# Strips and y of mixer A at other places of the transfer queue, and the next unit's queries copied one chunk later

**Profile.** One profiled execution on the slowest core, in us unless ns is written; L12 is line 12 of the kernel. 1 busy time (PEld: TensorE's weight loads), 2 busy tenths in 40 slices (PEclk: granted clock), 3 DMA queues, 4 the chain that ended last, 5 costly groups with the idle time before them and its releaser, 6 DMA issues.

```text
span 1647.2 us, 28427 instructions
## 1 busy us (share of the span) xinstructions
PE 1600.6 (97%) x9289; PEld 1409.9 (86%) x9289; DVE 1242.6 (75%) x2619; ACT 932.6 (57%) x1969; POOL 409.8 (25%) x554
## 2 busy tenths in 40 slices
PE   8999999999999999999999999999999999999997
PEld 7888888898788888899988888888887888888997
DVE  7877777777567777888877778777774777788874
ACT  8656656566456666433466565655555566664333
POOL 1633343333121210000144434344321222000000
PEclk9999999999999999999999999999999999999998
DMA  6232233322423222344432333223343322223443
GB/s 231 84 100 89 94 97 101 101 89 79 162 95 111 90 99 100 96 154 154 161 115 81 103 97 99 94 86 104 97 138 107 105 90 90 96 96 116 129 141 115
DMA packets 77510, 180.68 MB, mean 110 GB/s; under 512 B 9408, under 2 KB 13792, under 8 KB 70640
## 3 DMA queue, kind: packets, MB, share of 16 engines
q1 hardware_dynamic: 76960, 178.99, 33.0%
q10 hardware_dynamic: 432, 0.55, 0.1%
q0 software_dynamic: 32, 0.08, 0.0%
HBM read 163.25 MB, written 11.62 MB: 106 GB/s over the span
## 4 chain that ended last, share of the span: by engine, by line
PE 49%; issue 26%; POOL 16%; DVE 4%; ACT 2%; DMA 1%; POOLq 1%; DVEq 0%; SPq 0%; ACTq 0%
PE ps_proj L714 9%; PE ps_proj L715 9%; PE ps_proj L716 9%; POOL w_raw L2258 4%; POOL w_raw L2255 4%; POOL w_raw L2253 4%; POOL w_raw L2256 3%; DVE w_lo L1557 1%; PE ps_o L995 1%; PE ps_o L999 1%; PE ps_o L1000 1%; PE ps_o L824 1%; PE ps_s L799 1%; PE ps_s L984 1%; PE ps_s L983 1%
## 5 line engine op out<-in xcount | busy, mean ns | idle before, releaser
L1557 DVE TENSOR_TENSOR w_lo<-w_raw,w_hi 128x512 fp32r<-128x512 f32 (+1 forms) x528 | 445.7, 852 | 116.9 <-ACT w_hi L1094 112.3
L1094 ACT ACTIVATE w_hi<-w_raw 128x512 fp32r<-128x512 f32 (+1 forms) x528 | 377.6, 725 | 227.1 <-DVE w_raw L1926 76.1
L714 PE MATMUL ps_proj<-act_hi,w_hi 128*128 128x512 f32 x704 | 277.9, 395 | 0.0
L715 PE MATMUL ps_proj<-act_lo,w_hi 128*128 128x512 f32 x704 | 275.8, 392 | 0.0
L716 PE MATMUL ps_proj<-act_hi,w_lo 128*128 128x512 f32 x704 | 275.5, 391 | 0.0
L2253 POOL TENSOR_TENSOR w_raw<-w_raw 128x128 f32<-128x128 f32 x112 | 67.0, 599 | 396.6 <-DMA w_raw<-w 396.6
L716 PEld LDWEIGHTS ps_proj<-act_hi,w_lo 128*128 128x128 f32 x704 | 132.7, 189 | 28.6
L714 PEld LDWEIGHTS ps_proj<-act_hi,w_hi 128*128 128x128 f32 x704 | 133.2, 189 | 25.0
L715 PEld LDWEIGHTS ps_proj<-act_lo,w_hi 128*128 128x128 f32 x704 | 133.1, 189 | 24.4
L1159 ACT ACTIVATE probs<-probs,nmax 128x128 f32<-128x128 f32 (+3 forms) x128 | 72.2, 564 | 141.6 <-DVE nmax L1629 141.6
L1094 ACT ACTIVATE arena<-ps_t 128x512 fp32r<-128x512 f32 (+4 forms) x168 | 74.6, 449 | 135.6 <-PE ps_t L771 84.9
(11 more groups left out here) (376 smaller groups left out, 4515.0 us busy)
## 6 DMA issues: line engine op xcount, KB each, us to landing
w_raw<-w SPq DMA_DIRECT2D x322, 256.0 KB, 3.0
w_raw<-w SPq DMA_DIRECT2D x51, 1024.0 KB, 4.9
temp<-temp SPq DMA_DIRECT2D x72, 64.0 KB, 4.2
strips_tables<-ext SPq DMA_DIRECT2D x16, 256.0 KB, 3.9
temp<-xT SPq DMA_DIRECT2D x16, 256.0 KB, 4.4
xs<-xy SPq DMA_DIRECT2D x16, 256.0 KB, 4.4
temp<-xs SPq DMA_DIRECT2D x16, 256.0 KB, 4.1
strips_tables<-ext SPq DMA_DIRECT2D x16, 224.0 KB, 4.0
```

Of the source, the lines that this page charges most:

```text
L714: pe.matmul(dst, wh, act_hi[:, k, :], start=start, stop=False)
L715: pe.matmul(dst, wh, act_lo[:, k, :], start=False, stop=False)
L1094: return nc.scalar.activation(dst, src, ACT.Copy, scale=scale)
L1557: return nc.vector.tensor_tensor(dst, src, hi, ALU.subtract)
```

**Old kernel.**

| what | value |
|---|---|
| median of three runs | 1650.17 us |
| the profiled execution | 1649.05 us |
| its span | 1647.2 us |
| TensorE (PE) busy | 1600.6 us (97%) |
| VectorE (DVE) / ScalarE (ACT) / GpSimd (POOL) busy | 75% / 57% / 25% |
| granted TensorE clock, mean | 0.994 of full speed |
| TensorE's turns (line 771) waiting for VectorE's copy of the turn before | 28.3 us in 32 waits, longest 2.8 |
| DMA | 180.68 MB, 110 GB/s |

**Computes.**

```python
D_MODEL, SEQ, DEPTH, CHUNK, HEAD_DIM = 2048, 512, 2, 64, 64   # A: 16 heads; B: 16 query heads, 2 key heads
def hybrid_layer(x, norm_g, w_in, rel_bias, sinks, w_out, cos, sin):
    h = rmsnorm(x, norm_g)
    proj = jnp.einsum('bsd,de->bse', h, w_in)
    aq, ak, av, ag, bq, bk, bv, bg = jnp.split(proj, SPLITS, axis=-1)
    ya = chunk_relbias_attention(aq, ak, av, rel_bias) * jax.nn.silu(ag)   # 9-chunk band, bias by distance
    yb = swa_sink_gqa(apply_rope(bq), apply_rope(bk), bv, sinks) * jax.nn.silu(bg)
    return x + jnp.einsum('bse,ed->bsd', jnp.concatenate([ya, yb], axis=-1), w_out)

def reference(x, ...):
    for l in range(DEPTH):
        x = hybrid_layer(x, ...)
    return rmsnorm(x, final_norm_g)
```

**Modification.** The load of chunk 4 of the next unit and of chunks 5 and 6 are issued ahead of `keep_y` and no longer behind it; the strips are issued behind chunk 17 (chunk 1 of the next unit) and no longer behind chunk 19. On ScalarE and VectorE the two parts of the next unit's queries are copied at points 11 and 12, no longer at 10 and 11; the high part of the keys stays at 12, the low part at 13.

```diff
+Y_BEHIND = 7
+STRIPS_BEHIND = 17
...
-HI_Q_AT, LO_Q_AT, HI_K_AT, LO_K_AT = 10, 11, 12, 13
+HI_Q_AT, LO_Q_AT, HI_K_AT, LO_K_AT = 11, 12, 12, 13
...
                 load_strips(L, 0)
+                for j in range(4, Y_BEHIND):
+                    load_in(T, L, 1, j)
                 with sp.Fori(1, PAIRS - 1) as u:
-                    for j in range(4, 20):
+                    for j in range(Y_BEHIND, Y_BEHIND + 16):
                         load_in(T, L, u, j)
+                        if j == STRIPS_BEHIND:
+                            load_strips(L, u)
                     for par in range(2):
                         sp.sem_inc(w_in[par], 32)
-                    load_strips(L, u)
                     keep_y(L, u - 1)
-                for j in range(4, 16):
+                for j in range(Y_BEHIND, 16):
                     load_in(T, L, PAIRS - 1, j)
```

**Outcome.** The edit saved 1.6% of the run time.

The kernel takes 1624.78 us, the median of four runs (1622.79 to 1625.51), beside 1650.78 us, now also of four, for the kernel before on the same chip: a ratio of 0.9838, 95% interval 0.982 to 0.9856. The profiled execution took 1622.79 us; its span fell from 1647.2 to 1620.2 us.

A forecast was written before the change was run, and what follows sets the result against it. TensorE, busy 97% of the span, was taken to bound the kernel; 16.7 us at point 3 and 3.6 us at point 12, together 20.3 us, led to 1629 us, range 1623 to 1638.

The forecast's parts named there:

- The prediction's chain: Unit borders, point 3: chunk 4's load 4.6 us earlier, sums ready near 371.5 ahead of 374.5, wait gone, 16.7 us.
- The price of a wait: TensorE's waits, units 1 to 7: 1.39 us at point 3, 0.26 us at point 12, together 20.3 us to win.
- the restart behind a wait: TensorE after each wait: its restart adds a little to the gain; no size given.
- a new small wait: TensorE, elsewhere: may take back as much as the restart adds; no size given.
- The queries' gain: Point 12: the queries' copy one point later falls into a gap on ScalarE, giving 14 x 0.26 = 3.6 us.
- the strongest counter-case: VectorE's low part of queries at point 12 delays chunks by 1.39 us; time near 1650 us; chance of the same 0.03.
- The strips: Transfer queue: the strips go out earlier and cost nothing, their readers being behind them by a unit.
- the 2.81 us turn wait of the last unit: TensorE's turn wait in the last unit: it stays at 2.81 us.

**Why the time was forecast on the right side, and the gain too small.**

**The main cause** is the place of y, the finished output of a pair of heads, in the transfer queue. Before, the load of the next unit's weight chunk 4 stood behind y in SyncE's program order. At the border of units 6 and 7 VectorE had made the low part that the load waits for by 364.83, but the load went out at 369.64, behind y; GpSimd's sums, ScalarE's high part and the copy of a turn behind it came late, and TensorE stood at point 3 of the unit (points 0 to 15 are the places of its 16 chunks), before the turn that needs this copy. With the loads of chunks 4 to 6 put ahead of y, and nothing else changed, the kernel took 1630.86 us against 1649.42, and the 12 waits at point 3 were gone. With chunk 4 alone ahead of y it took 1632.96, so it is this one load that counts. The rest of the gain, some 6.5 us, is the later copy of the next unit's queries: with both moves the kernel took 1624.35 us.

The queue's waits for the y of mixer A before; in the kernel after no such wait is left:

```profile
SPq L508 <- DVE xy L1706: 68.5, 12, 5.7
```

The Trainium skill states in "DMA: Bandwidth & Descriptors", section "Anatomy of one DMA — SWDGE (gpsimd) path", that a DMA engine does not wait on semaphores, and that any such wait is done by the issuing sequencer ahead of dispatch. SyncE's queue in the trace agrees: it stood 12 times for y, and the load behind y went out only after it, 4.81 us after its own condition was met.

**The prediction's chain held at point 3.** It said that the load would go out some 4.6 us earlier, the sums be ready ahead of ScalarE, and the wait go. Measured from the value products of point 14, the matmuls of the attention just before the border, the load went out 4.1 us earlier (7.57 us behind them before, 3.48 after). In the run with y alone moved it was 4.7; with the queries copied later as well, the low part that the load waits for came 0.6 us later. The four sums took 3.3 us and not the 2.5 that the prediction counted with, but the chunk was there 3.0 us after its issue and not 3.85. So they were ready at 361.9, 2.8 us before ScalarE took them, where the prediction had 3.0.

**The price of a wait was too small.** This is the step that was sized wrongly. The prediction counted TensorE's idle times in the timeline, 12 x 1.39 us at point 3 and 14 x 0.26 us at point 12, together 20.3 us, and called the restart behind a wait "a little" that a new small wait might take back. No new wait came in these units. From the start of the matmul before to the start of the turn the waits cost 1.55 and 0.42 us, since the shown end of that matmul lies 0.16 us behind the moment at which the next could start. By the distances between the value products it is 12 x 1.55 + 14 x 0.44 = 24.8 us. So the waits were worth 4.5 us more than their idle times, and the median fell by 26.0. The Trainium skill says in "Perfetto Trace Analysis", section "Tensor Engine Instruction", that the end of a matmul in a profile is estimated and not observed. The trace agrees: matmuls that it shows with 0.28 us each start 0.12 us apart.

**The queries' gain does not stand by itself.** The prediction set down 14 x 0.26 us for copying the next unit's queries one point later, as a term of its own. With the old queue this later copy alone made the kernel slower, 1654.65 us against 1649.42: VectorE did the low part at point 12, in the row of work that ends with y, y went out 0.77 us later against the value products, the waits at point 3 grew by 7.7 us in all, and at four borders the granted clock fell, at 1.5 us each. With the high part still at point 11 and the low part put back there from point 12, the kernel took 1646.19 us, against 1649.60 for the kernel before beside it. Once y no longer held up the load of chunk 4, the low part at point 12 cost nothing: with y and the queries both moved the kernel took 1624.35 us, with y alone 1630.86. So the strongest counter-case that the prediction named, VectorE passing the low part's time on, is real, by way of y; it lives by y's old place.

**The strips** of position bias cost and brought nothing, as forecast: moved alone they gave 1649.61 us against 1649.42, and the change without them took 1624.35 us, with them 1624.78.

**The rest.** The prediction said that the 2.81 us turn wait of the last unit, after unit 7, stays. It fell to 2.34 in the first layer, and from 2.74 to 2.33 in the second. With y alone moved it was 2.69 and 2.68; with the queries alone moved 2.34 in both layers, but 2.90 and 2.91 with their low part at point 11. So it goes with the low part at point 12; how is not shown. In the second layer the way from that turn, at point 3, to the one at point 6 also fell from 12.35 to 10.73 us, since the clock did not drop in this execution. The 3 us from that turn on, in the kernel before and in the kernel after (the stretch, its length, busy time and instructions of the five engines, the granted clock, the DMA's share and GB/s):

```profile
1240.75:1243.75 3.00, 3.00 (x9) 2.60 (x10) 0.57 (x2) 1.45 (x4) 0.00 (x0) 0.53 0.01 3
...
1215.84:1218.84 3.00, 3.00 (x15) 2.60 (x16) 0.75 (x3) 1.83 (x5) 0.00 (x0) 1.00 0.01 3
```

1.6 us of the 27.0 us of span come from there, and they aren't the change's for certain, as the last section shows.

**What to carry to other kernels.**

In a queue that one engine issues in order, look at each transfer's wait and at what stands behind it: a store that waits for the end of a unit belongs behind the loads that the start of the next unit needs. Two small moves that each touch the same chain are to be timed together and apart, as here one loses without the other and gains with it. Price a wait of TensorE by the distance between starts in a unit that waits and one that doesn't, not by the idle time shown.

**What the runs showed of the hardware that was not expected.**

Waits of the same length cost differently. The granted clock is given as a share of full speed. With only the queries' copies moved, a wait of 2.07 us at one border was followed by a granted clock of 0.55 over 3 us, and at another, also after 2.07 us, by 1.00. After unit 7, behind a wait of 2.34 us in both layers, the kernel with y and the queries moved ran at 0.51 over the next 3.5 us in the first layer and at 1.00 in the second. The two stretches of that kernel (the stretch, its length, busy time and instructions of the five engines with TensorE first, the granted clock, the DMA's share and GB/s):

```profile
420.60:424.10 3.50, 3.50 (x10) 3.01 (x11) 0.79 (x3) 1.86 (x5) 0.00 (x0) 0.51 0.00 0
1216.90:1220.40 3.50, 3.50 (x17) 3.02 (x18) 1.25 (x4) 2.13 (x5) 0.00 (x0) 1.00 0.01 2
```

TensorE got 10 matmuls done in the first and 17 in the second. The Trainium skill names in "TensorE: Matmul & The Clock Gate", Part 1, two levels of the clock, 1.2 and 2.4 GHz; the 0.51 and 1.00 agree with them. After the 12 waits of 1.33 to 1.77 us at point 3 in the kernel before, the way to point 8 never showed such a loss. With the queries' copies alone moved, by one point, the waits were 1.89 to 2.37 us, and behind four of 12 it did; with the low part back at point 11 it showed behind none, after waits of up to 2.06 us. What decides between two equal waits stays open.
